# PEER up projection on Trainium2: activations held, weights streamed, fetched rows added by VectorE

## The diff under test

The up weights are laid out by expert instead of by output column. In each tile, the 128 x 128 blocks of activations (three blocks of tokens, `q`) are now held, and the weights stream past, 512 columns at a time. The sums of all 128 tiles stay in six PSUM banks, and start from the residual, which TensorE transposes in (`residual_first`). The fetched rows are no longer added by TensorE: VectorE multiplies each by its weight and adds it into two more PSUM banks (`row_add`), one row for nearly each tile. The additions to `xt` go away. The last three tiles run block by block, so that each block's sums can be copied out as it ends. After layer 0 the sums are transposed back into `xt` by TensorE (`turn_back`) and the squares of the next norm are taken from the rows; after layer 1 the rows are stored as they are.

```diff
-    for v in range(PUP):
-        if v >= 4:
-            pe.wait_ge(s.added, was["added"] + v - 3)
-        g = v // 8
-        columns_step(pe, u0 + v, ps[:, v % 4, 0:TD], up_hi[g % 2], up_lo[g % 2], ...
-        for q in quads_at(v):
-            rows_up(q)
+    def residual_first(q):
+        for c in range(DC):
+            pe.matmul(ps[:, SUM_BANKS[q][c // 4], c % 4 * P:(c % 4 + 1) * P], xt[:, c, (q + 1) * P:(q + 2) * P], ident,
+                      start=c % 4 == 0, stop=False, skip_group_check=True)
+    def rows_up(v, q):
+        b = (u0 + v) % WRING
+        hi, lo = up_hi[v // 8 % 2][:, v % 8, q * P:(q + 1) * P], up_lo[v // 8 % 2][:, v % 8, q * P:(q + 1) * P]
+        for d in range(2):
+            w_hi, w_lo = wh[:, b, d * 512:(d + 1) * 512], wl[:, b, d * 512:(d + 1) * 512]
+            out = ps[:, SUM_BANKS[q][d], :]
+            pe.matmul(out, hi, w_hi, start=False, stop=False, skip_group_check=True)
+            pe.matmul(out, hi, w_lo, start=False, stop=False, skip_group_check=True)
+            last = pe.matmul(out, lo, w_hi, start=False, stop=v == PUP - 1, skip_group_check=True)
+        return last
+    for v in range(PUP - FINAL):
+        wait_lo(pe, u0 + v)
+        pe.wait_ge(s.gated_lo, was["gated_lo"] + v + 1)
+        for q in range(TT - 1):
+            last = rows_up(v, q)
+        last.then_inc(tiles_done, 1)
...
+    for q in range(TT - 1):
+        for v in range(PUP - FINAL, PUP):
+            ...
+            last = rows_up(v, q)
+        if layer == 0:
+            turn_back(q)
+    if layer == 0:
+        turn_back(TT - 1)
```

```diff
+    ROW_TILE = [4 + k * 119 // P for k in range(P)]
+    def row_add(k):
+        dve.wait_ge(up_gathered[k % UP_RING], 16 * (layer * UP_COUNT[k % UP_RING] + k // UP_RING + 1))
+        ...
+        dve.scalar_tensor_tensor(out=row_sum, in0=ring[UP_ORDER[k % UP_RING]], scalar=hid_g[:, k:k + 1],
+                                 in1=row_sum, op0=ALU.mult, op1=ALU.add).then_inc(s.row_summed, 1)
     for v in range(PUP):
...
-        if g + 1 < GROUPS:
-            gate_slice(g + 1, k)
-        dve.wait_ge(tiles_done, u0 + v + 1)
-        dve.tensor_tensor(xt[:, k, G:T], xt[:, k, G:T], ps[:, v % 4, 0:TD], ALU.add).then_inc(s.added, 1)
-        if g + 1 < GROUPS:
-            gated_lo(g + 1, k)
+        if v + GROUP < PUP:
+            gate_slice((v + GROUP) // 8, v % 8)
+        for k in rows_at(v):
+            row_add(k)
+        if 1 <= v and v + GROUP <= PUP:
+            gated_lo((v + GROUP - 1) // 8, (v - 1) % 8)
```

More of the change, by code:

```diff
@@ L141, in build @@
             pass
-        NORM = {"squared": DC, "summed": DC - 2, "totalled": 1, "mean": 1, "root": 1, "inverse": 1, "scaled": DC, "hi": DC, "lo_even": DC // 2, "lo_odd": DC // 2, "spread": 1}
+        SUMMED = {"squared": DC, "summed": DC - 2, "totalled": 1}
+        NORM = {**SUMMED, "mean": 1, "root": 1, "inverse": 1, "scaled": DC, "hi": DC, "lo_even": DC // 2, "lo_odd": DC // 2, "spread": 1}
         (n_squared, n_summed, n_totalled, n_mean, n_root, n_inverse, n_scaled, n_hi, n_lo_even, n_lo_odd, n_spread) = (
@@ L152, in norm_sems @@
             s.scaled, s.hi, s.lo_even, s.lo_odd, s.spread = n_scaled, n_hi, n_lo_even, n_lo_odd, n_spread
-            s.was = {k: turn * total for k, total in NORM.items()}
+            s.was = {k: (turn - (turn > 2) * (k in SUMMED)) * total for k, total in NORM.items()}
             return s
@@ L160, in build @@
                 "turned": 1, "turn_copied": 1, "equals": UNITS, "g_scaled": UNITS, "experts": 1, "gelu_done": PDOWN, "onehots": UNITS,
-                "gate_made": 2 * UNITS, "gate_copied": 2 * UNITS, "dotted": P, "hid_g": 1, "w_made": 1, "w_turned": 1, "w_copied": 1,
-                "z_cleared": 1, "z_ready": G // 16, "quads": G // 4, "acc_copied": 1, "acc_turned": 2, "rows_added": 2,
-                "gated": PUP, "gated_hi": PUP, "gated_lo": PUP, "added": PUP,
+                "gate_made": 2 * UNITS, "gate_copied": 2 * UNITS, "dotted": P, "hid_g": 1, "w_made": 1,
+                "x_turned": 1, "row_summed": P, "rows_taken": 1, "sums_ready": TT - 2, "taken_even": TT - 1, "taken_odd": TT - 1,
+                "gated": PUP, "gated_hi": PUP, "gated_lo": PUP,
                 "hid_stored": 16 * (GROUPS - 1), "gate_stored": 16 * GATE_BLOCKS // 2}
@@ L173, in peer_sems @@
             s.gelu_done, s.onehots, s.gate_made, s.gate_copied = (sem(tag + k) for k in ("_gelu_done", "_onehots", "_gate_made", "_gate_copied"))
-            s.dotted, s.hid_g, s.w_made, s.w_turned, s.w_copied, s.z_cleared, s.z_ready = (
-                sem(tag + k) for k in ("_dotted", "_hid_g", "_w_made", "_w_turned", "_w_copied", "_z_cleared", "_z_ready"))
-            s.quads, s.acc_copied, s.acc_turned, s.rows_added = (sem(tag + k) for k in ("_quads", "_acc_copied", "_acc_turned", "_rows_added"))
+            s.dotted, s.hid_g, s.w_made, s.x_turned, s.row_summed = (
+                sem(tag + k) for k in ("_dotted", "_hid_g", "_w_made", "_x_turned", "_row_summed"))
+            s.rows_taken, s.sums_ready, s.taken_even, s.taken_odd = (
+                sem(tag + k) for k in ("_rows_taken", "_sums_ready", "_taken_even", "_taken_odd"))
             s.hid_stored = [sem(f"{tag}_hid_stored{b}") for b in range(2)]
@@ L179, in peer_sems @@
             s.group_loaded = [sem(f"{tag}_group_loaded{b}") for b in range(2)]
-            s.gated, s.gated_hi, s.gated_lo, s.added = (sem(tag + k) for k in ("_gated", "_gated_hi", "_gated_lo", "_added"))
+            s.gated, s.gated_hi, s.gated_lo = (sem(tag + k) for k in ("_gated", "_gated_hi", "_gated_lo"))
             return s
         peer = peer_sems("peer")
+        back_turned, back_low, back_high, row_squares = sem("back_turned"), sem("back_low"), sem("back_high"), sem("row_squares")
+        ss_act, ss_dve = sem("squares_by_act"), sem("squares_by_dve")
         WAS = [{k: layer * total for k, total in PEER.items()} for layer in range(2)]
@@ L287, in norm_square, with norm_root, norm_hi @@
             act.activation(sq[:, c % 2, :] if c else sq_sum, xt[:, c, :], ACT.Square).then_inc(s.squared, 1)
-        def norm_hi(act, s):
+        def norm_root(act, s):
             act.wait_ge(s.mean, s.was["mean"] + 1)
             act.activation(root, root, ACT.Sqrt).then_inc(s.root, 1)
+        def norm_hi(act, s):
             for c in range(DC):
@@ L317, in norm_spread, with norm_mean, norm_dve @@
             last.then_inc(s.spread, 1)
-        def norm_dve(dve, s, col):
+        def norm_mean(dve, s):
             dve.wait_ge(s.totalled, s.was["totalled"] + 1)
             dve.tensor_scalar(root, ps[:, 7, 0:TT], 1.0 / D, EPS, ALU.mult, ALU.add).then_inc(s.mean, 1)
+        def norm_dve(dve, s, col):
             dve.wait_ge(s.root, s.was["root"] + 1)
@@ L332, in norm_dve @@
                     wait_norm_lo(dve, s, c - NORM_RING)
+                if s is sn and c == 4:
+                    dve.wait_ge(back_high, 1)
                 dve.scalar_tensor_tensor(out=nrm[:, c % NORM_RING, :], in0=xt[:, c, :], scalar=gain[:, col + c:col + c + 1], in1=ps[:, 7, :],
@@ L432, in attention_act @@
                 split_hi(act, n)
+            norm_root(act, an)
             norm_hi(act, an)
@@ L748, in attention_dve @@
             dve.tensor_scalar(sub_gain, gain[:, G_SUB:G_SUB + 1], 1.0 - LAMBDA_INIT, None, ALU.mult).then_inc(a_lam, 1)
+            norm_mean(dve, an)
             norm_dve(dve, an, G_ATT)
@@ L907, in build @@
         columns_t = side[:, 0:3 * TD].rearrange("p (q t) -> p q t", q=3)
-        zeroed = side[:, 0:1088].rearrange("p (b z) -> p b z", b=2)
+        row_sq = small[:, 80:85]
+        taken = arena[:, 9216:13312].rearrange("p (q d) -> p q d", q=TT)
+        squares_dve = arena[:, 0:512]
+        squares_act = arena[:, 5120:9216].rearrange("p (q d) -> p q d", q=TT)
+        SUM_BANKS = ((2, 3), (5, 6), (4, 7))
+        TURN_BANK = (0, 0, 2, 5)
+        FINAL = WRING
         oph_flat, opl_flat = (a.rearrange("p b c t -> p (b c t)") for a in (oph, opl))
@@ L920, in build @@
         x_rows = ps[:, 5:7, :].rearrange("p b t -> p (b t)")
-        acc = ps[:, 5:7, :]
+        row_sum = ps[:, 0:2, :].rearrange("p b t -> p (b t)")
         iota8 = ps[:, 4, 0:KEYS][:, None, :].to_broadcast([P, 8, KEYS])
@@ L945, in build, with rows_at @@
         ROUTE_DOTS, UNIT_DOTS, TAIL_DOTS = 60, 60, 8
-        QUADS = G // 4
         DENSE = (0, 1, 7)
-        QUAD_TILE = [13 + q * 32 // 10 for q in range(QUADS)]
-        W_TILE = 3
+        X_TURN_TILE = 1
+        ROW_TILE = [4 + k * 119 // P for k in range(P)]
         def units_at(h):
             return [u for u in range(UNITS) if UNIT_TILE[u] == h]
[L954 to L959, removed]
+        def rows_at(v):
+            return [k for k in range(P) if ROW_TILE[k] == v]
         def dot_tile(k):
@@ L977, in build @@
         GATHER_UP_AT = [PDOWN - 4] + [dot_tile(P - DOWN_RING + i) + 1 for i in range(DOWN_RING)]
```

(186 more changed lines are left out.)

7 lines of the change are left out of this document (1 added, 6 removed).

## The computation

```python
idx = e1 * PEER_NKEYS + e2
g = jax.nn.softmax(top, axis=-1)
hid = jax.nn.gelu(jnp.einsum('td,thkd->thk', xb, expert_down[idx]).astype(jnp.float32))
return jnp.einsum('thk,thkd->td', (g * hid).astype(xb.dtype), expert_up[idx])
```

## Baseline

| | value |
|---|---|
| median of 3 runs | 3306.61 us |
| span of the profiled execution | 3303.6 us |
| busy: PE (TensorE), DVE (VectorE), ACT (ScalarE), POOL (GpSimd) | 3242.8, 1739.7, 1392.5, 1866.1 us |
| chain that ended last | PE 82%, DVE 12%, issue 2% |
| of it L254, L255, L256 (`columns_step`) | 21% each |
| of it L1260 (quads of fetched rows) | 4% |
| DVE gate product L1433, low part L1439, weight split L221, in the up stage | 552, 552, 1226 ns each |
| DVE addition to the residual L1462 | 554 ns each, 256 of them |
| DVE dot of a fetched row, one operand in PSUM, L1304 | 1216 ns each |
| starts of the 1st and the 128th L1462 of layer 0 | 1075.39 and 1672.37 us |
| from the 128th L1462 to the next norm's mean (L321) | 1672.37 to 1675.00 us |
| 9 plain fp32 matmuls of 128 columns (L1224) | 1.17 us together |

### Its profile

The page is one execution under the profiler, slowest core; times in us unless marked ns, Lnnn a source line. Parts: engine busy times, 40 slices in busy tenths (PEclk is TensorE's granted clock), DMA queues, the critical chain, the costliest instruction groups (busy, mean ns, idle before and its releaser), DMA issues.

```text
span 3303.6 us, 48436 instructions
## 1 busy us (share of the span) xinstructions
PE 3242.8 (98%) x18888; PEld 2979.3 (90%) x18888; DVE 1739.7 (53%) x3840; ACT 1392.5 (42%) x2521; POOL 1866.1 (56%) x1079
## 2 busy tenths in 40 slices
PE   7998999999999999999999999999999999999999
PEld 6766899999999988888988878999999999888889
DVE  5254167996773444444432311789867634444443
ACT  4354233338884333333333332333488743333332
POOL 4323358986656355555354653689865564555552
PEclk9998999999999999999999999999999999999999
DMA  3211237888999688888532222489899987888883
GB/s 118 83 33 34 94 121 280 309 317 304 335 335 357 244 327 335 333 325 322 198 109 96 77 102 79 148 313 323 299 330 330 332 337 267 319 330 331 334 330 121
DMA packets 260227, 801.98 MB, mean 243 GB/s; under 512 B 23968, under 2 KB 73120, under 8 KB 259488
## 3 DMA queue, kind: packets, MB, share of 16 engines
q1 hardware_dynamic: 186272, 530.41, 44.5%
q0 software_dynamic: 73728, 268.47, 21.5%
HBM read 699.17 MB, written 99.61 MB: 242 GB/s over the span
## 4 chain that ended last, share of the span: by engine, by line
PE 82%; DVE 12%; issue 2%; POOL 1%; ACT 1%; DMA 1%; DVEq 0%; POOLq 0%; ACTq 0%
PE banks L254 21%; PE banks L256 21%; PE banks L255 21%; PE banks L1224 5%; PE banks L1260 4%; DVE arena L1304 2%; PE banks L269 1%; PE banks L270 1%; PE banks L271 1%; DVE arena L1379 1%; DVE gathered_rows L1304 1%; PE banks L1192 1%; PE banks L602 1%; DVE arena L1383 1%; DVE side L1321 1%
## 5 line engine op out<-in xcount | busy, mean ns | idle before, releaser
L221 POOL TENSOR_TENSOR weights_lo<-raw_ring,weights_hi 128x1024 fp32r<-128x1024 f32 x498 | 1247.9, 2507 | 1118.7 <-ACT weights_hi L215 1116.6
L254 PE MATMUL banks<-operand_hi,weights_hi 128*128 128x384 f32 (+1 forms) x4648 | 1604.0, 345 | 2.0 <-ACT arena L1100 1.2
L256 PE MATMUL banks<-operand_hi,weights_lo 128*128 128x384 f32 (+1 forms) x4648 | 1584.0, 341 | 0.0
L255 PE MATMUL banks<-operand_lo,weights_hi 128*128 128x384 f32 (+1 forms) x4648 | 1583.8, 341 | 0.0
L254 PEld LDWEIGHTS banks<-operand_hi,weights_hi 128*128 128x128 f32 x4648 | 872.9, 188 | 78.9 <-issue 54.3
L215 ACT CAST weights_hi<-raw_ring 128x1024 fp32r<-128x1024 f32 x624 | 653.4, 1047 | 641.2 <-PE banks L256 563.5
L255 PEld LDWEIGHTS banks<-operand_lo,weights_hi 128*128 128x128 f32 x4648 | 873.0, 188 | 21.4 <-issue 1.4
L256 PEld LDWEIGHTS banks<-operand_hi,weights_lo 128*128 128x128 f32 x4648 | 872.4, 188 | 21.7
L1462 DVE TENSOR_TENSOR residual<-residual,banks 128x384 f32<-128x384 f32 x256 | 141.9, 554 | 666.4 <-PE banks L256 666.4
L1100 ACT ACTIVATE arena<-banks 128x384 f32<-128x384 f32 x256 | 126.1, 493 | 540.3 <-PE banks L256 532.6
L1065 ACT CAST operand_hi<-arena 128x384 fp32r<-128x384 f32 x256 | 130.8, 514 | 267.7 <-DVE arena L1433 267.7
(11 more groups left out here) (210 smaller groups left out, 2902.3 us busy)
## 6 DMA issues: line engine op xcount, KB each, us to landing
raw_ring<-weight_tiles SPq DMA_DIRECT2D x624, 512.0 KB, 4.2
gate_scratch<-arena SPq DMA_DIRECT2D x24, 2048.0 KB, 14.4
arena<-gate_scratch SPq DMA_DIRECT2D x128, 384.0 KB, 7.6
hid_scratch<-arena SPq DMA_DIRECT2D x60, 768.0 KB, 7.3
arena<-hid_scratch SPq DMA_DIRECT2D x120, 384.0 KB, 5.9
arena<-up,side POOLq DMA_INDIRECT x146, 7.4
residual<-x_t SPq DMA_DIRECT2D x2, 1024.0 KB, 6.5
arena<-key_t SPq DMA_DIRECT2D x2, 1024.0 KB, 4.8
```

The source lines that it names most:

```text
L221: eng.tensor_tensor(wl[:, b, :], raw[:, n % RING, :], wh[:, b, :].bitcast(F32), ALU.subtract).then_inc(done, 1)
L254: pe.matmul(out, w_hi, x_hi[:, c, :], start=start and c == 0, stop=False)
L255: pe.matmul(out, w_hi, x_lo[:, c, :], start=False, stop=False)
L256: last = pe.matmul(out, w_lo, x_hi[:, c, :], start=False, stop=stop and c == DC - 1)
```

## A guess before measuring

The prediction took TensorE to bound both up stages. From 3306.6 us it took 150 for work removed, added 15 for additions and a longer path and 3 for late tiles: 3175 us, range 3152 to 3205.

## Measured

The kernel now needs 4.3% less time.

The changed kernel took 3166.9 us (median of 4 runs, 3163.92 to 3168.41) against 3307.02 us for the kernel before (median of 4): a ratio of 0.957, 95% interval 0.9556 to 0.9583, so 140 us less. The profiled executions have spans of 3162.2 and 3303.6 us.

What follows compares the result with a forecast made beforehand.

Steps and rivals of the forecast that it cites:

- TensorE bounds the up stages, so what leaves it there leaves the time: Both up stages: TensorE is busy without a gap for 460 us of layer 0's, VectorE for 204 us of them.
- A quad costs 2.0 us, 32 of them 64 a layer, and 2 for what belongs to them: Up stages: each group summing fetched rows delays TensorE about 2.0 us, 64 us a layer; clearing and transposes about 2.
- A tile goes from 4.16 to 4.09 us, 9 us a layer: Up-stage tiles: 24 matmuls taking 4.16 us become 18 taking 4.09, saving 0.07 us a tile, 9 us a layer.
- Additions on TensorE and a longer path into the norm, 15 us in all: Residual matmuls 4 us a layer, turning back 4 us in layer 0, path into next norm 3 us longer: 15 in all.
- Late tiles, 3 us: Up stages: an allowance of 3 us for late tiles, with DMA closest to its limit at about 350 GB/s.
- VectorE's work fits: 3.1 us a tile: Up stages: gates 0.55, low part 0.55, half a split 0.61, rows 1.35 make 3.1 us of a 4.09 us tile.
- The way to a slower time: a late row or gate load stops VectorE, it splits its weight tile late, TensorE waits, 3330 us: Up stages: late loads delay VectorE's weight split; TensorE waits, say, 0.6 us on each of 256 tiles, 3330 us; slower 0.03.

## Afterwards

### Why the prediction was right

The prediction was 3175 us, range 3152 to 3205; measured 3166.9. Main cause of the outcome: the matmuls that weighted and summed the fetched rows, 32 groups of eight (quads) a layer, left TensorE, which was busy without a gap, for VectorE, which had room. With only that done to the kernel before it took 3182.0 us against 3308.7, 127 us less; with only the rest done, it took 3304.4, 4 us less.

- *TensorE bounds the up stages, so what leaves it there leaves the time*: held. It was busy for 516 of 516 us of layer 0's stage in the changed kernel too, and the two up stages became 71.7 and 73.5 us shorter.
- *A quad costs 2.0 us, 32 of them 64 a layer, and 2 for what belongs to them*: right in kind, sized too low. The prediction took the quad to end with the start of the first matmul behind it. The second starts late too, 0.28 us after the first and not 0.17, as the trace of the kernel before shows (the last matmul ahead of the quad starts at 1299.21):

```profile
1301.34 0.44 PE L254 MATMUL banks<-operand_hi,weights_hi 128*128 128x384 f32 x1
1301.62 0.34 PE L255 MATMUL banks<-operand_lo,weights_hi 128*128 128x384 f32 x1
```

  Without the quad the matmul at 1301.62 would have started at 1299.56, so the quad costs 2.06 us, 66 a layer, and all that is not tiles took 69.5 us before. That is 3.5 us a layer more than was reckoned.
- *A tile goes from 4.16 to 4.09 us, 9 us a layer*: held; it is 4.08, 10 a layer. The columns streamed are the same, 24 x 384 = 18 x 512, so this comes from fewer matmuls: at the granted clock of 1.00, which is 2.4 GHz, 384 columns are 160 ns and start 173 apart, 512 are 213 and start 227 apart, about 13 ns on top of each either way, and six matmuls less a tile save 0.08 us. The Trainium skill ("TensorE: Matmul & The Clock Gate", "Wait — 56ns, not 53.3ns?") gives columns / 2.4 GHz + about 2.5 ns for a warm array, measured on other matmuls. The trace agrees that the part on top does not grow with the columns, but it is 13 ns in these fp32r matmuls, and that is the figure that counts here.
- *Additions on TensorE and a longer path into the norm, 15 us in all*: 17 to 18, near, and partly by luck, since two wrong prices offset each other. The residual took 5.3 us a layer and the fetched tokens' transposes 0.8, where 4 were reckoned. The price of 0.13 us a matmul was a misreading: the trace shows a plain fp32 matmul as two records, so nine records are four and a half matmuls. It is 5.28 / 24 = 0.22 us. A transpose shows as one record, and eight of them took 0.8 us, so turning the sums back cost less than the 4 us reckoned: 1.6 in the stage, the rest in the path to the SGU layer. That path grew by 2.5 us in all (3 were reckoned), the end by 0.9, which was not in the sum.
- *Late tiles, 3 us*: none came, and no wait of TensorE. DMA, which the prediction put closest to its limit at about 350 GB/s, carried 367 at a share of 0.97 from 1200 to 1300 us (337 over the whole stage), and 372 in a window of the kernel in which only the rows had moved, with TensorE busy for all of it.
- *VectorE's work fits: 3.1 us a tile*: it fits, but less easily. Busy time was 426 / 516 x 4.08 = 3.4 us a tile. The difference is stalls inside its two-input operations while GpSimd works (last section).
- *The way to a slower time: a late row or gate load stops VectorE, it splits its weight tile late, TensorE waits, 3330 us*: no late load did this in any run, but the second half of the chain is real. With each row added twice the kernel took 3331.1 us, and TensorE waited 101 times for weights that VectorE had split late, because VectorE had too much work. That the two times are nearly equal is chance.

The sum missed by 10 us (132 less than before was reckoned, the spans differ by 141.4), and its misses partly cancel: 7 us more from the quads and what belongs to them, 3 more from the tiles, 3 for late tiles that did not come, against 3 more for the additions.

The two halves need each other less than they seem to. With the rows alone on VectorE, which kept its addition to the residual, VectorE was busy for 119.4 of 120 us and TensorE waited only 4.5 us. The remaining step to the whole change, 3182.0 to 3166.9, is 15 us. The traces put 16 of them into the two up stages (538.5 and 536.6 us there, 530.3 and 528.5 in the changed kernel), take 3 back at the longer ends, and leave about 4 outside the up stages, whose cause stays open. Within the stages the tiles alone are 20; the waits and the old turn of the rows' sums, against the residual's matmuls, were not measured one by one. The streamed form alone gives 4 us: its tiles save 20, and the additions above take most of that back.

### What to carry to other kernels

Where TensorE is busy without a gap, look for what it does beside the wide matmuls. Here the fetched rows took 11% of its up stage, and VectorE, idle for more than half of it, took them over without one wait of TensorE in the changed kernel's up stages. Count the receiving engine's room with its stalls, and test it: here 1.4 us more a tile turned a gain of 140 us into a loss of 22. Turning the same product round (weights held and activations streamed, or the reverse) moved little here, since the columns stayed the same; it was worth what a matmul costs beyond its columns, and what it freed elsewhere.

### What was not expected

VectorE's operations with two SBUF inputs stall behind GpSimd's. L1468, the low part of the activations, took 1189 ns in the mean (median 557); before, the same operation took 560 in the mean (median 551). The timeline of the kernel after shows one:

```profile
1297.59 1.28 DVE L1488 SCALAR_TENSOR_TENSOR banks<-pair,side,banks 128x1024 f32<-128x1024 f32 x1
...
1297.97 2.40 POOL L225 TENSOR_TENSOR weights_lo<-raw_ring,weights_hi 128x1024 fp32r<-128x1024 f32 x1 [3.28 <-ACT weights_hi L219]
1298.78 2.01 DVE L1468 TENSOR_TENSOR operand_lo<-arena,operand_hi 128x384 fp32r<-128x384 f32 x1
```

and that of the kernel with only the rows moved another:

```profile
1291.67 2.77 POOL L220 TENSOR_TENSOR weights_lo<-raw_ring,weights_hi 128x1024 fp32r<-128x1024 f32 x1
1292.11 2.75 DVE L1389 TENSOR_TENSOR arena<-arena 128x384 f32<-128x384 f32 x1
```

Both short operations end 0.42 us after GpSimd's: 1300.79 against 1300.37, 1294.86 against 1294.44. They are no exceptions: between 1100 and 1580 us of the kernel after, 58 of the 116 operations of L1468 start while GpSimd splits weights, and every one of these ends 0.40 to 0.43 us after it, while the other 58 take 0.55 us. In the kernel before, from 1100 to 1650 us, none starts at such a time and none is stalled. The row's addition, whose other wide input is in PSUM, overlaps GpSimd's operation in the first excerpt and keeps its 1.28 us; over all rows it stays between 1.27 and 1.29. So the change's row additions are not stalled here, but they shift the two-input operations into GpSimd's time. The Trainium skill ("SBUF — State Buffer", "Who interferes with whom") says that a VectorE instruction with two SBUF inputs contends with a GpSimd instruction that reads SBUF, and that the one issued later blocks. The trace agrees: in both excerpts GpSimd's operation starts first. No run here took GpSimd's operations away, so the cause is read from the timelines and not shown by experiment.
